# Four row buffers, an earlier request for x rows, and a third gathered lot in the second PEER layer

**Trace summary.** How to read it: one execution, slowest core, us unless ns; L and a number is a source line. 1 busy time by engine, 2 the same in 40 slices (tenths; PEclk the granted TensorE clock), 3 DMA queues, 4 the chain that set the end, 5 groups by cost and what they waited for, 6 DMA issues and landing times.

```text
span 2705.4 us, 54332 instructions
## 1 busy us (share of the span) xinstructions
PE 2618.1 (97%) x19613; PEld 2512.6 (93%) x19613; DVE 1982.8 (73%) x4143; ACT 1471.5 (54%) x3159; POOL 762.5 (28%) x699
## 2 busy tenths in 40 slices
PE   9999999999998999999999999999999999999998
PEld 9899999999997989799999999899988999988998
DVE  6869987787777767779877777677778766566665
ACT  7453345555554655653345556566646755556554
POOL 1033682232233214125752112221244400012000
PEclk9999999999999999999999999999999999999999
DMA  5045428887887864156338777787734145542454
GB/s 179 16 138 192 152 77 287 292 312 262 294 299 271 297 213 149 55 190 191 114 125 281 279 263 263 246 273 266 269 127 149 40 158 192 171 148 83 160 192 134
DMA packets 164193, 527.62 MB, mean 195 GB/s; under 512 B 20016, under 2 KB 39984, under 8 KB 164016
## 3 DMA queue, kind: packets, MB, share of 16 engines
q1 hardware_dynamic: 137424, 436.49, 48.7%
q0 software_dynamic: 25440, 88.89, 8.9%
q10 hardware_dynamic: 1152, 0.07, 0.0%
HBM read 515.66 MB, written 9.70 MB: 194 GB/s over the span
## 4 chain that ended last, share of the span: by engine, by line
PE 80%; DVE 13%; DMA 3%; ACT 1%; issue 1%; POOL 1%; POOLq 0%; ACTq 0%; DVEq 0%; SPq 0%
PE banks L933 44%; PE banks L1268 14%; PE banks L1269 7%; PE banks L1209 2%; PE banks L1187 2%; PE banks L1078 2%; DMA meta_row<-in_peer_u_rows,meta_expert 1%; PE banks L974 1%; DVE arena L2505 1%; DVE w_lo L596 1%; DVE work L2566 1%; PE banks L1564 1%; DVE meta_row L2563 1%; PE banks L969 1%; DVE arena L2452 1%
## 5 line engine op out<-in xcount | busy, mean ns | idle before, releaser
L589 ACT ACTIVATE w_hi<-ring 128x512 fp32r<-128x512 f32 x1448 | 909.7, 631 | 772.0 <-PE banks L933 454.4
L933 PE MATMUL banks<-x_both,w_hi 128*128 128x224 f32 (+2 forms) x5504 | 961.3, 279 | 6.7 <-POOL x_both L3077 5.9
L933 PEld LDWEIGHTS banks<-x_both,w_hi 128*128 128x128 f32 x5504 | 841.1, 191 | 15.7 <-issue 6.0
L933 PE MATMUL banks<-x_both,w_lo 128*128 128x224 f32 (+2 forms) x2752 | 764.5, 278 | 0.0
L605 DVE TENSOR_TENSOR w_lo<-ring,w_hi 128x1024 fp32r<-128x1024 f32 x434 | 531.5, 1225 | 276.0 <-ACT w_hi L589 274.2
L1268 PE MATMUL banks<-x_both,w_hi 128*128 128x448 f32 x2016 | 645.9, 378 | 22.8 <-DVE w_lo L605 21.6
L596 DVE TENSOR_TENSOR w_lo<-ring,w_hi 128x512 fp32r<-128x512 f32 x580 | 415.9, 728 | 260.4 <-ACT w_hi L589 259.6
L1269 PE MATMUL banks<-x_both,w_lo 128*128 128x224 f32 x2016 | 537.1, 266 | 0.0
L933 PEld LDWEIGHTS banks<-x_both,w_lo 128*128 128x128 f32 x2752 | 525.6, 191 | 0.0
L1268 PEld LDWEIGHTS banks<-x_both,w_hi 128*128 128x128 f32 x2016 | 381.8, 189 | 60.5 <-DVE w_lo L605 24.9
L1269 PEld LDWEIGHTS banks<-x_both,w_lo 128*128 128x128 f32 x2016 | 388.3, 193 | 0.0
(11 more groups left out here) (406 smaller groups left out, 3634.1 us busy)
## 6 DMA issues: line engine op xcount, KB each, us to landing
ring<-in_peer_v SPq DMA_DIRECT2D x256, 512.0 KB, 4.9
ring<-in_peer_u SPq DMA_DIRECT2D x184, 512.0 KB, 3.6
arena<-in_peer_u SPq DMA_DIRECT2D x72, 512.0 KB, 3.7
ring<-in_mlp_up SPq DMA_DIRECT2D x64, 512.0 KB, 3.5
ring<-in_mlp_down SPq DMA_DIRECT2D x64, 512.0 KB, 3.5
ring<-w_peer_query SPq DMA_DIRECT2D x32, 512.0 KB, 3.5
ring<-w_fox_proj SPq DMA_DIRECT2D x24, 512.0 KB, 3.5
ring<-w_nsa_proj SPq DMA_DIRECT2D x20, 512.0 KB, 3.6
```

Of the source, the lines that this page charges most:

```text
L589: act.activation(w_hi[:, hn % SPLITS], raw_half(hn), ACT.Copy).then_inc(hi_ready, 1)
L933: mm = pe.matmul(out, w_at(w), x, start=start and j == 0, stop=stop and j == 2, skip_group_check=True)
```

**Starting point.**

- median of 3 runs: 2726.76 us (2714.95 to 2727.58)
- profiled execution's own time: 2707.2 us
- its span: 2705.4 us
- TensorE matmul busy: 2618.1 us, 97%
- VectorE busy: 1982.8 us, 73%
- ScalarE busy: 1471.5 us, 54%
- GpSimd busy: 762.5 us, 28%
- mean granted TensorE clock: 0.988
- DMA traffic: 527.62 MB, mean 195 GB/s
- chain that ended last: TensorE 80%, VectorE 13%, DMA 3%

**Computes.**

```python
def chunk(xc):                                     # 128 tokens
    q = (xc @ wq).reshape(PEER_CHUNK, PEER_HEADS, 2, PEER_HALF)
    s1 = jnp.einsum('chd,kd->chk', q[:, :, 0], sk1)
    s2 = jnp.einsum('chd,kd->chk', q[:, :, 1], sk2)
    v1, i1 = lax.top_k(s1, PEER_TOPK)
    v2, i2 = lax.top_k(s2, PEER_TOPK)
    cand_s = (v1[..., :, None] + v2[..., None, :]).reshape(PEER_CHUNK, PEER_HEADS, PEER_TOPK * PEER_TOPK)
    cand_i = (i1[..., :, None] * PEER_KEYS + i2[..., None, :]).reshape(PEER_CHUNK, PEER_HEADS, PEER_TOPK * PEER_TOPK)
    top_s, top_pos = lax.top_k(cand_s, PEER_TOPK)
    expert = jnp.take_along_axis(cand_i, top_pos, axis=-1)
    gate = jax.nn.softmax(top_s.astype(jnp.float32), axis=-1).astype(xc.dtype)
    act = jax.nn.gelu(jnp.einsum('cd,chkd->chk', xc, u_tab[expert]), approximate=False)
    return jnp.einsum('chk,chkd->cd', gate * act, v_tab[expert])
```

**Patch.**

`meta_row` gets two companions in a free part of the arena, so that four rows can be in flight; the wait before each gather goes back four uses in place of two. The x rows of a layer's last lot are asked for during the lot before it (after row 28 of 32). The second layer hands a third lot (the last 48 tokens go by gathers) at the spacing that the first layer has, and its early experts, token pairs and dense pass go over 208 tokens. Gathers now also wait for the last spread to be stored. Three semaphores of a later stage are merged into one, with the same order.

```diff
+ROW_SLOTS = 4
+LOTS = 3
 GATHERED = [dict(first=0, dot=9, gelu=43, add=46, every=2, sum=84),
             dict(first=META + MOVED, dot=88, gelu=119, add=122, every=1.9),
             dict(first=2 * META + MOVED, dot=152, gelu=183, add=186, every=1.9),
-            dict(first=META + MOVED, dot=9, gelu=60, add=63, every=3.25),
-            dict(first=2 * META + MOVED, dot=114, gelu=165, add=168, every=3.25)]
+            dict(first=MOVED, dot=9, gelu=43, add=46, every=2, sum=84),
+            dict(first=META + MOVED, dot=88, gelu=119, add=122, every=1.9),
+            dict(first=2 * META + MOVED, dot=152, gelu=183, add=186, every=1.9)]
...
-    ("peer_select", dict(layer=1, tokens=SEQ, moved=MOVED, gathered=(3, 4))),
-    ("dense", dict(chunks=2 * KEYS - EARLY[1], what="peer", tokens=MOVED, n=KEYS, early=EARLY[1], layer=1,
-                   gathered=(3, 4), finals=NC)),
+    ("peer_select", dict(layer=1, tokens=SEQ, moved=MOVED - META, gathered=(3, 4, 5))),
+    ("dense", dict(chunks=2 * KEYS - EARLY[1], what="peer", tokens=MOVED - META, n=KEYS, early=EARLY[1], layer=1,
+                   gathered=(3, 4, 5), finals=NC)),
...
+        free_at = 224 * KEYS
+        row_slots = [meta_row[:, 0], meta_row[:, 1], arena[:, free_at:free_at + D],
+                     arena[:, ARENA - (NC * T0 + 3 * T0):ARENA - (NC * T0 + 3 * T0) + D]]
...
                 pool.wait_ge(spread_summed, select["gg0"] + s["tokens"] // 2)
+                pool.wait_ge(spread_stored, select["gg0"] + s["tokens"] // 2)
                 for b, o in enumerate(s["gathered"]):
                     for g in range(2 * META_PICKS):
                         j = g % META_PICKS
-                        if g >= 2:
-                            pool.wait_ge(meta_row_used, meta_used(o, g - 1))
-                        elif b and g == 0:
-                            pool.wait_ge(meta_row_used, meta_used(o, 0))
+                        if g >= ROW_SLOTS:
+                            pool.wait_ge(meta_row_used, meta_used(o, g - ROW_SLOTS + 1))
+                        elif b and g < ROW_SLOTS - 1:
+                            pool.wait_ge(meta_row_used, meta_used(o - 1, 2 * META_PICKS - ROW_SLOTS + g + 1))
                         elif b:
                             pool.wait_ge(meta_added, o)
-                        pool.indirect_dma_start(meta_row[:, g % 2], None, u if g < META_PICKS else v,
-                                                bass.IndirectOffsetOnAxis(ap=meta_expert[:, o, j:j + 1], axis=0))\
-                            .then_inc(meta_row_landed[g % 2], 16)
-                        if b and g == 1:
-                            if x_rows[o] is meta_x:
-                                pool.wait_ge(meta_summed, o)
-                            else:
-                                pool.wait_ge(gated_f32_ready, s["d0"] + s["n"])
+                        pool.indirect_dma_start(row_slots[g % ROW_SLOTS], None, u if g < META_PICKS else v,
+                                                bass.IndirectOffsetOnAxis(ap=meta_expert[:, o % LOTS, j:j + 1], axis=0))\
+                            .then_inc(meta_row_landed[g % ROW_SLOTS], 16)
+                        if b and g == ROW_SLOTS - 1 and x_rows[o] is meta_x:
+                            pool.wait_ge(meta_summed, o)
                             load_meta_x(s, b)
+                        if g == 27 and b + 1 < len(s["gathered"]) and x_rows[o + 1] is work:
+                            pool.wait_ge(gated_f32_ready, s["d0"] + s["n"])
+                            load_meta_x(s, b + 1)
```

More of the change, by code:

```diff
@@ L255, in build_program @@
         meta_x = sb("meta_x", [P, D])
-        meta_expert = sb("meta_expert", [P, len(GATHERED), META_PICKS], I32)
-        meta_small = sb("meta_small", [P, len(GATHERED), 3, META_PICKS])
+        meta_expert = sb("meta_expert", [P, LOTS, META_PICKS], I32)
+        meta_small = sb("meta_small", [P, LOTS, 3, META_PICKS])
         small = sb("small", [P, 96])
@@ L277, in build_program @@
                   for o in range(len(GATHERED))]
-        meta_weight, meta_act, meta_coef = ([meta_small[:, o, i] for o in range(len(GATHERED))] for i in range(3))
+        meta_weight, meta_act, meta_coef = ([meta_small[:, o % LOTS, i] for o in range(len(GATHERED))] for i in range(3))
         class Carve:
@@ L354, in build_program @@
         onehot2 = work[:, 0:1024].rearrange("p (a t k) -> p a t k", a=4, t=2)
+        free_at = 224 * KEYS
+        row_slots = [meta_row[:, 0], meta_row[:, 1], arena[:, free_at:free_at + D],
+                     arena[:, ARENA - (NC * T0 + 3 * T0):ARENA - (NC * T0 + 3 * T0) + D]]
+        assert free_at + D <= ARENA - (NC * T0 + 3 * T0) and free_at >= max(s["moved"] for s in stages if "moved" in s) * KEYS
         def gates_of(k, tokens):
@@ L492, in build_program @@
         meta_x_turned, meta_x_ready, meta_x_moved = (sem(n) for n in ("meta_x_turned", "meta_x_ready", "meta_x_moved"))
-        meta_row_landed = [sem(f"meta_row_landed{j}") for j in range(2)]
+        meta_row_landed = [sem(f"meta_row_landed{j}") for j in range(ROW_SLOTS)]
         meta_q_ready = sem("meta_q_ready")
@@ L529, in build_program @@
         rope_hi, qk_hi, zeros_set, masks_rounded = sem("rope_hi"), sem("qk_hi"), sem("zeros_set"), sem("masks_rounded")
-        v_hi_ready, decay_hi, decay_split = sem("v_hi_ready"), sem("decay_hi"), sem("decay_split")
+        v_hi_ready, decay_split = sem("v_hi_ready"), sem("decay_split")
         pair_scored, pair_max, pair_exp, pair_coef = (sem(n) for n in ("pair_scored", "pair_max", "pair_exp", "pair_coef"))
@@ L544, in build_program, with tails_through, rows_landed @@
         cmp_hidden_ready, cmp_out_summed = sem("cmp_hidden_ready"), sem("cmp_out_summed")
-        forget_summed, forget_parts, forget_abs = sem("forget_summed"), sem("forget_parts"), sem("forget_abs")
+        forget_steps, forget_parts = sem("forget_steps"), sem("forget_parts")
+        def tails_through(layer):
+            return sum((SEQ - s["moved"]) // META for s in peer_selects[:layer + 1])
         peer_selects = [s for s in stages if s["kind"] == "peer_select"]
+        def rows_landed(o, g):
+            return 16 * (2 * META_PICKS * o // ROW_SLOTS + g // ROW_SLOTS + 1)
         def meta_used(o, n):
@@ L1672, in fox_proj @@
                     mm = pe.matmul(banks[0:16, 4, 0:SEQ], forget_w[:, c], squares[:, c, META:T0], start=c == 0, stop=c == NC - 1)
-                mm.then_inc(forget_summed, 1)
+                mm.then_inc(forget_steps, 1)
                 pe.wait_ge(bank_free, s["bf0"] + 12)
@@ L1919, in copy_gathered_picks @@
                 def copy_gathered_picks():
-                    for b in range(2):
-                        rows = slice(MOVED - P + b * META, MOVED - P + (b + 1) * META)
+                    for b in range((SEQ - moved) // META):
+                        rows = slice(moved - P + b * META, moved - P + (b + 1) * META)
                         for name, src in (("expert", pk["pickedi"].rearrange("p (h j) -> p h j", h=HEADS)), ("weight", pk["gate"])):
@@ L1941, in peer_select @@
                     if g == P // 2:
-                        act.wait_ge(gathered_picks_stored, 64 * (s["layer"] + 1))
+                        act.wait_ge(gathered_picks_stored, 32 * tails_through(s["layer"]))
                     if g == 8 * EARLY_BESIDE:
@@ L2249, in fox_proj @@
                 steps.link(act.activation(fz[0:16, 1], fz[0:16, 1], ACT.Exp, scale=-1.0))
-                act.activation(fz[0:16, 2], fz[0:16, 1], ACT.Ln, bias=1.0).then_inc(forget_abs, 1)
+                act.activation(fz[0:16, 2], fz[0:16, 1], ACT.Ln, bias=1.0).then_inc(forget_steps, 1)
                 for m in range(16, 24):
@@ L2256, in fox_proj @@
                         act.activation(decay[0:16, 0:SEQ], fz[0:16, 4], ACT.Copy)
-                        act.activation(decay[0:16, SEQ:SEQ + P], fz[0:16, 4, 0:P], ACT.Copy).then_inc(decay_hi, 1)
+                        act.activation(decay[0:16, SEQ:SEQ + P], fz[0:16, 4, 0:P], ACT.Copy).then_inc(forget_steps, 1)
                 act.wait_ge(half_used, 2 * (s["n0"] + 24))
@@ L2591, in gathered_dot @@
                         dve.wait_ge(meta_x_moved, rows_stored(s) + 16 * (o - s["gathered"][0] + 1))
-                    dve.wait_ge(meta_row_landed[j % 2], 16 * (META_PICKS * o + j // 2 + 1))
-                    dve.tensor_tensor_reduce(meta_row[:, j % 2], meta_row[:, j % 2], x_rows[o][:, :], scale=1.0, scalar=0.0,
+                    row = row_slots[j % ROW_SLOTS]
+                    dve.wait_ge(meta_row_landed[j % ROW_SLOTS], rows_landed(o, j))
+                    dve.tensor_tensor_reduce(row, row, x_rows[o][:, :], scale=1.0, scalar=0.0,
                                              op0=ALU.mult, op1=ALU.add, accum_out=meta_act[o][:, j:j + 1])\
@@ L2602, in gathered_add @@
                         steps.link(dve.tensor_tensor(coef, meta_act[o], meta_weight[o], ALU.mult))
-                    dve.wait_ge(meta_row_landed[g % 2], 16 * (META_PICKS * o + g // 2 + 1))
```

(28 more changed lines are left out.)

**Forecast.** TensorE was taken to set the pace in the dense stages, with slack on VectorE. Terms of 19 + 3 + 5 + 14 + 7 - 4 = 44 us saved, taken as 41 for overlap, gave 2686 us, range 2665 to 2707.

**After the run.** The kernel now needs 1.6% less time.

The kernel after took 2680.65 us (median of 3 runs, 2676.26 to 2683.37) where the kernel before took 2726.76 us: the ratio is 0.9839, with a 95% interval of 0.9802 to 0.9876. In a second measurement, 4 runs beside 7 of before, it was 0.985 (0.9814 to 0.9887; 2682.76 us against 2718.41). So the kernel is faster by more than the noise, by 1.5 to 1.6 per cent; where only a change of 2 per cent counts, it is the same. The profiled execution after took 2676.26 us, its span was 2674.2 us.

What follows compares the result with a forecast made beforehand.

Steps and rivals of the forecast that it cites:

- Late x: First dot of each layer's last lot: an earlier x request removes both VectorE waits, about 19 us saved.
- Four buffers: First layer's downs: four row buffers take out some waits on gathered rows, 3 us saved.
- Narrower ups: Second layer's up matmuls: 16 of 224 columns fewer, 5 us taken where column scaling would give 17.5 us.
- Narrower downs: Second layer's down matmuls: 16 of 224 columns fewer, 14 us taken where column scaling would give 22.6 us.
- Pairs and early experts: Second layer's selection: eight token pairs fewer save about 7 us, early experts included.
- The third lot's price: Second layer: row operations nearly all hidden in VectorE's slack; turning, storing and summing on TensorE and GpSimd cost 4 us.
- The rival: First layer's loss comes from three dense lots, not late x; four rows in flight delay weights: 2733 us, slower 0.02.

**Why the prediction was right, and where its terms were not.**

The forecast of 2686 us (2665 to 2707) and its direction held; the sum behind it held less well, and part of the closeness is luck. The forecast was 41 us saved. Up to the last down the traces show 33.3 us saved: 16.5 us in the first layer's downs, 13.1 in the second's, 7.8 on the token pairs, less 2.5 on the second layer's ups and 1.2 on its early experts (0.4 us lie elsewhere). The medians show 46.1 us in the first measurement and 35.7 in the second. The three runs of before from which the forecast was counted down have a median of 2726.76 us, 8 us over that of 30 later runs, and this made up for the saving that was put too high. The chance of 0.90 for "faster" fits the direction; by a measure of 2 per cent neither the measured ratio (0.9839) nor the forecast's own (0.985) is more than "the same".

**The main cause.** Gathered rows and x rows now reach VectorE in time in both dense stages, so the low weight parts that VectorE makes for TensorE's down matmuls are no longer late. In the first layer, where neither the lots nor the columns change, four kernels show what each of the two edits does. Those with four buffers also carry the change of the second layer, which comes later in time. These are the lengths of the first layer's downs, with TensorE's waits for low parts in brackets:

| first layer's downs, us | x rows asked for late | x rows asked for sooner |
|---|---|---|
| two row buffers | 350.3 (14.9) | 344.3 (9.2) |
| four row buffers | 341.4 (9.1) | 333.8 (1.6) |

Alone the sooner request brings 6.0 us and the buffers 8.9, together 16.5. In the second layer the sooner request is worth 10.2 us of the downs and the four buffers 14.0, as the third lot is there. On top of it the third lot and its narrower pass are worth 16.4 us. By the medians: with two buffers in place of four and everything else of the change kept, the time was 2713.14 us, ratio 0.998 to before; with the x request put back late, 2700.14 us; with two lots and 224 columns in the second layer, 2699.13 us; with the whole change 2682.76 us. The three losses, 30.4, 17.4 and 16.4 us, add up to more than the change gives: each edit is worth most with the other two in place.

**Late x, 19 us predicted: right in sum, less so by layer.** With four buffers it is 17.4 us in the time and 7.6 + 10.2 = 17.8 us in the two down stages, where 11.5 and 8.3 were predicted. The reading, matmuls missing from the windows that hold VectorE's two waits (9.4 and 6.9 us), gave a good size. But on the kernel before, with two buffers and two lots in the second layer, the same request alone brought only 6.4 us (0.9967): 6.0 us in the first layer's downs and 3.6 in the second's.

**Four buffers, 3 us predicted for the first layer's downs: too small.** They bring 8.9 us there with the late x request and 10.5 with the sooner one. The profile before had the size: VectorE waited 8.5 us for gathered rows (4.6 and 3.9 us), all in the first layer. What the sum did not say is that the third lot depends on them: with two buffers the second layer's downs took 338.7 us in place of 324.7. A row takes some 1.8 us to issue and 6.3 to 7.3 us to land (medians of 398 to 1960 us). With two buffers its gather is issued when the row two before it has been used. At a row every 1.9 steps of 2.4 to 2.5 us (4.6 to 4.8 us), less the 1.2 us of the use itself, it has some 8 us by estimate where it needs 8 to 9, and comes just late, as VectorE's 22.4 us of waits for rows in the second layer's downs showed. At a row every 3.25 steps, the spacing before, it has some 15 us, and no wait for rows was in that layer's traces with two buffers; four buffers did not shorten its downs there (336.7 us against 334.2). The prediction said that the third lot's row work hides in VectorE's slack; that needs the four buffers, and even so not all of it hides.

**Narrower ups, 5 us predicted: nothing came.** Ups went one in 111 ns at 224 columns and at 208. The weight-load row is busy for the whole of both stretches (49.90 and 50.00 of 50 us), where it has gaps in the downs (47.23 us), so the loads and not the columns seem to set their pace; no run changed the loads. The page "TensorE: Matmul & The Clock Gate" of the Trainium skill, section "LDWEIGHTS (loading the stationary operand)", puts a load at its columns divided by 1.2 ns, so by estimate 107 ns for the 128 columns of these weights. The profile's record of one load is longer (191 ns), but records overlap, and 448 loads began in 50 us, one in 111 ns at 224 columns: the pace agrees with the page's figure.

**Narrower downs, 14 us predicted: right for the pair, not for the stage.** A pair of down matmuls fell from 315 to 300 ns, 15 us over 1024 pairs. The second layer's downs fell by 13.1 us (11.3 us in the second trace), although the x wait left them as well, put at 8.3 us in the sum. Some 6 to 8 us went to VectorE's row work: with its dots and adds cut to a sixteenth of each row, and the gathers whole, the downs took 318.8 us in place of 324.7 and 326.5. One stall in the middle stays in that run too.

**Pairs and early experts, 7 us predicted: 7.8 us on the pairs,** where eight fewer of 0.83 us would be 6.7, less 1.2 us on the early experts in the first trace (0.4 us gained in the second).

**The third lot's price, 4 us predicted: undersized on the downs.** It costs 2.2 to 2.5 us on the ups, where TensorE sums the lot and nothing was won on the columns. On the downs the 6 to 8 us above are the price of all three lots' row work, so the most that the third can cost by it. The run with two lots and 224 columns gives 3 to 8 us: its downs were 12.0 us longer where the pairs alone would make 15, and 5 of its own are a stall as they begin.

**The rival,** 2733 us through a dense row schedule that is heavy in itself, did not come: the first layer's downs, with three lots before and after, fell by 16.5 us. It was nearest with two buffers, where the gain was gone. Its other half, that four rows in flight delay the weights, is in the traces in part: a chunk of down weights took 4.4 us to land in the second layer's downs before and 6.0 us after. It goes with the third lot and not with four rows in flight, as it is 5.9 us with two buffers and 4.9 us with two lots and four.

**What stays open.** Why one chunk of weights is late in the middle of the second layer's downs, at the cost of some 20 to 35 matmuls, with and without VectorE's row work. And why the stages behind, of which the change touches three semaphores only, scattered from 731 to 746 us over the executions: it goes with stretches of matmuls that kept one of two paces (163.5 or 169.9 us for 1440 of them), and what chooses the pace was not tried. The profiled execution of before was the fastest there.

**What to carry to other kernels.**

A buffer ring hides its latency only at the spacing that it is used with: count issue and landing against buffers times spacing before making the schedule denser. Here two buffers were enough at a row every 3.25 steps and cost 14.0 us of one stage at a row every 1.9. Waits for rows that the profile shows before are worth about their length (8.5 us shown, 8.9 us won), even beside another wait of the same engine. A narrower moving operand gained nothing where the weight-load row was full; look there first. And when two waits feed the same engine, do not expect the sum of both from one edit: with the x wait of 9.4 us gone, waits for rows grew by 7.6 us and the stage gained 6.0 us.

**What the runs showed of the hardware that was not expected.**

- The pace of fp32r matmuls with 128x128 weights did not change between 224 and 208 columns (449 and 450 in 50 us), while pairs with 448 or 416 columns in one of the two matmuls did (315 to 300 ns).
- Matmuls with 256 columns in unchanged stages behind the downs kept one of two paces over a whole stretch, differing between executions of the same kernel. In the windows of the two executions of the kernel after, first and second, at full clock and with 98.86 us busy in both:

```profile
2141.00:2241.00 100.00, 98.86 (x869) 98.46 (x868) 63.12 (x120) 57.23 (x119) 2.90 (x4) 1.00 0.52 169
```

```profile
2141.00:2241.00 100.00, 98.86 (x840) 98.42 (x839) 60.82 (x118) 54.13 (x115) 3.40 (x4) 1.00 0.51 164
```

  Two such stretches of 1440 matmuls each took 163.5 or 169.9 us in every one of the eight traces, 3.9% apart. The stages behind the downs took 731.1 and 733.2 us where both were fast, 741.2 to 744.1 us where one was slow, and 746.4 us where both were. What chooses the pace was not tried.
- A wait of VectorE for x cost TensorE a wait of about its length (9.4 and 9.1 us, 6.9 and 6.7 before; 9.3 and 9.1, 10.7 and 10.5 with four buffers and the late request). The granted clock fell in the 20 us that hold the end of such a wait, to 0.74 in the first layer before (810 to 830 us) and 0.71 in the second with the late request (1770 to 1790 us), and to 0.91 in the window of the kernel after that holds its one stall (1736 to 1756 us). So the missing matmuls, 11.5 and 8.3 us by their count before, are more than the waits.
